# Attention loop: the row maximum ahead of copy and division, scores three pairs ahead, the convolution's head mean ahead of the last modulation chunk

**Profiler page.** The page is one execution under the profiler, slowest core; times in us unless marked ns, Lnnn a source line. Parts: engine busy times, 40 slices in busy tenths (PEclk is TensorE's granted clock), DMA queues, the critical chain, the costliest instruction groups (busy, mean ns, idle before and its releaser), DMA issues.

```text
span 1630.7 us, 25505 instructions
## 1 busy us (share of the span) xinstructions
PE 1325.3 (81%) x11484; PEld 895.3 (55%) x11484; DVE 306.1 (19%) x745; ACT 160.5 (10%) x322; POOL 40.1 (2%) x84
## 2 busy tenths in 40 slices
PE   5996967665565656665655999999999999999998
PEld 4784555333333333333334676888444686888843
DVE  2335241111111111111113022323111101100001
ACT  4113100000000000000001032200001100100000
POOL 1201000000000000000001000000000000000000
PEclk9999999888888898888888999999999999999999
DMA  9949589999999999999999332234223443444441
GB/s 370 383 168 330 219 366 431 432 429 432 432 428 431 433 429 430 432 430 430 432 429 401 106 131 99 102 133 155 103 103 105 153 154 104 158 153 155 155 155 51
DMA packets 86583, 447.31 MB, mean 274 GB/s; under 512 B 3916, under 2 KB 35824, under 8 KB 72064
## 3 DMA queue, kind: packets, MB, share of 16 engines
q1 hardware_dynamic: 84256, 441.20, 67.8%
q10 hardware_dynamic: 1008, 3.74, 0.6%
q0 software_dynamic: 1264, 1.55, 0.4%
HBM read 445.41 MB, written 1.06 MB: 274 GB/s over the span
## 4 chain that ended last, share of the span: by engine, by line
issue 86%; PE 9%; DMA 2%; DVE 1%; POOL 1%; POOLq 0%; ACT 0%; DVEq 0%; SPq 0%
PE PS L1398 3%; PE PS L1384 2%; DMA mem<-in_w_mod 2%; PE PS L1467 2%; PE PS L1331 1%; DVE mem L893 0%; PE PS L1323 0%; PE PS L1569 0%; PE PS L1528 0%; ACT mem L625 0%; DVE mem L903 0%; PE PS L1407 0%; DVE mem L934 0%; PE PS L1437 0%; POOL mem L521 0%
## 5 line engine op out<-in xcount | busy, mean ns | idle before, releaser
L1569 PE MATMUL PS<-mem 128*32 128x192 f32 x4096 | 183.4, 333 | 109.2 <-DMA mem<-in_w_up 55.2
L1577 PE MATMUL PS<-mem 128*32 128x256 f32 x1536 | 143.3, 549 | 125.8 <-DMA mem<-in_w_down 119.9
L1569 PEld LDWEIGHTS PS<-mem 128*32 128x32 f32 x4096 | 138.4, 112 | 157.5 <-issue 68.9
L1612 PE MATMUL PS<-mem 128*128 128x256 f32 (+1 forms) x768 | 172.7, 385 | 0.8 <-DVE mem L1132 0.8
L1577 PEld LDWEIGHTS PS<-mem 128*32 128x32 f32 x1536 | 63.9, 153 | 197.9 <-DMA mem<-in_w_down 130.4
L1612 PEld LDWEIGHTS PS<-mem 128*128 128x128 f32 x768 | 144.9, 190 | 24.9 <-DVE mem L1132 1.2
L1318 PE MATMUL PS<-mem 128*128 128x512 f32 x320 | 139.4, 593 | 1.0 <-DVE mem L1223 1.0
L1882 PE MATMUL PS<-mem 128*128 128x256 f32 x640 | 138.3, 379 | 0.0
L1882 PEld LDWEIGHTS PS<-mem 128*128 128x128 f32 x640 | 121.5, 190 | 16.5
L1318 PEld LDWEIGHTS PS<-mem 128*128 128x128 f32 x320 | 60.2, 190 | 75.2 <-issue 73.5
L1887 PE MATMUL PS<-mem 128*128 128x512 f32 x176 | 75.7, 592 | 0.0
(11 more groups left out here) (296 smaller groups left out, 1066.9 us busy)
## 6 DMA issues: line engine op xcount, KB each, us to landing
mem<-in_w_gate SPq DMA_DIRECT2D x32, 3072.0 KB, 38.0
mem<-in_w_up SPq DMA_DIRECT2D x32, 3072.0 KB, 40.9
mem<-in_w_down SPq DMA_DIRECT2D x32, 3072.0 KB, 38.7
mem<-in_w_in SPq DMA_DIRECT2D x26, 2048.0 KB, 8.6
mem<-in_w_mod SPq DMA_DIRECT2D x12, 2048.0 KB, 16.7
mem<-in_w_ffn_in SPq DMA_DIRECT2D x22, 1024.0 KB, 6.8
mem<-in_w_ffn_out SPq DMA_DIRECT2D x5, 2048.0 KB, 7.9
mem<-in_w_ret_out SPq DMA_DIRECT2D x4, 2048.0 KB, 8.0
```

The lines of the kernel that those rows point to most:

```text
L1569: last = mm(PS[32 * gg:32 * gg + 32, 2 * h + 1, 192 * j:192 * j + 192], xTe[:, h, c, :], w[:, o:o + 192], start=c == 0 and j == 0, stop=c ...
L1577: last = mm(PS[32 * gg:32 * gg + 32, 2 * h, 0:256], hTe[:, h, j, :], slots[:, 3 * h + 2, o:o + 256], start=j == 0, stop=j == JE - 1, skip_ ...
L1612: last = mm(PS[:, bank, off:off + n], w[:, c, col:col + P], rhs(c), start=c == 0, stop=c == KD - 1, skip_group_check=True)
```

**Starting point.**

- median of three runs: 1636.22 us (1635.77 to 1638.15)
- profiled execution: own time: 1632.48 us
- profiled execution: span of the trace: 1630.7 us
- TensorE busy in the whole span: 1325.3 us (81%)
- VectorE / ScalarE busy in the whole span: 306.1 us (19%) / 160.5 us (10%)
- first transposition of the loop starts: 132.07 us
- first row maximum inside the loop starts: 135.05 us
- last pair's transposition starts: 162.94 us
- stretch 148.40 to 153.00 (one pair): TensorE busy 3.15, VectorE 2.93, ScalarE 1.93 us; granted clock 1.00; DMA share 0.98
- stretch 182 to 198 (output projection): TensorE busy 16.00 us; granted clock 1.00; DMA share 0.50

**Computes.**

```python
def attend(q, k, v):
    s = jnp.einsum('bqgrd,bkgd->bgrqk', q, k, preferred_element_type=jnp.float32) * (HEAD_DIM ** -0.5)
    p = jax.nn.softmax(s, axis=-1).astype(v.dtype)
    return jnp.einsum('bgrqk,bkgd->bqgrd', p, v)

def short_conv(gb, gc, u, conv_w):
    v = gc * u
    vp = jnp.pad(v, ((0, 0), (1, 1), (0, 0)))
    y = conv_w[0] * vp[:, :-2] + conv_w[1] * vp[:, 1:-1] + conv_w[2] * vp[:, 2:]
    return gb * y

def merge_out(a, cv, attn_g, conv_g, w_out):
    return jnp.concatenate([head_rms(a, attn_g, N_HEADS), head_rms(cv, conv_g, CONV_HEADS)], axis=-1) @ w_out
...
    x_new = x + gt1 * merge_out(ax, convx, attn_out_g, conv_out_g, w_out)
    hx2 = rms_norm(x_new, norm2_g) * (1.0 + sc2) + sh2
    x_new = x_new + gt2 * hier_moe(hx2, w_group, w_router, w_gate, w_up, w_down)
```

**Patch.** VectorE's order in the loop was: division of pair p+1, copy of pair p, maximum of pair p+2, and at p = 1 the whole product of the convolution. It becomes: maximum of p+2, copy of p, division of p+1, and in each of the first four rounds one quarter of the product. TensorE forms the scores of pair 2 ahead of the loop and, in round p, those of pair p+3. The convolution's head mean moves ahead of the last modulation chunk. `conv_done` counts to four (`CV`) where it counted to one.

```diff
@@ ScalarE
                 if t == 0:
-                    a.wait_ge(S["conv_done"], 1)
+                    a.wait_ge(S["conv_done"], CV)
@@ VectorE
             for p in range(N_PAIRS):
+                if p + 2 < N_PAIRS:
+                    row_max(p + 2)
+                v.wait_ge(S["pT_psum"], p + 1)
+                v.tensor_copy(pT[:, p % 2, 0, :], PS[:, 4, :]).then_inc(S["pT_evac0"], 1)
                 if 1 <= p < N_PAIRS - 1:
                     divided(p + 1)
-                v.wait_ge(S["pT_psum"], p + 1)
-                v.tensor_copy(pT[:, p % 2, 0, :], PS[:, 4, :]).then_inc(S["pT_evac0"], 1)
-                if p + 2 < N_PAIRS:
-                    row_max(p + 2)
-                if p == 1:
+                if p < CV:
                     v.wait_ge(S["convsd_done"], 1)
-                    for m in range(CV):
-                        last = v.scalar_tensor_tensor(mixT[:, CV + m, :], yT[:, m, :], V["conv_out_g"][:, m:m + 1], sqT[:, m, :],
-                                                      ALU.mult, ALU.mult)
-                    last.then_inc(S["conv_done"], 1)
+                    v.scalar_tensor_tensor(mixT[:, CV + p, :], yT[:, p, :], V["conv_out_g"][:, p:p + 1], sqT[:, p, :],
+                                           ALU.mult, ALU.mult).then_inc(S["conv_done"], 1)
@@ TensorE
             conv_blocks(W_U, 2 * CV)
-            for k in range(5, 8):
-                modulate_B(k)
+            modulate_B(5)
+            modulate_B(6)
             pe.wait_ge(S["convsq_done"], 1)
             for b in range(2):
                 last = mm(PS[:, 6 + b, :], K["headmean"], flat(sqT)[:, 512 * b:512 * b + 512], start=True, stop=True)
             last.then_inc(S["convms_psum"], 1)
+            modulate_B(7)
+            scores(2)
             pe.wait_ge(S["modB_rows"], 2)
...
                 if p >= 1:
                     weighted(p - 1)
-                if p + 2 < N_PAIRS:
-                    scores(p + 2)
+                if p + 3 < N_PAIRS:
+                    scores(p + 3)
             head_mean(0)
             pe.wait_ge(w_full[4], 16 * used[4])
-            pe.wait_ge(S["conv_done"], 1)
+            pe.wait_ge(S["conv_done"], CV)
```

**Outcome.** The edit saved 0.77% of the run time.

The changed kernel took 1623.40 us (median of six runs, 1622.36 to 1625.04) against 1636.71 us of the kernel before (six runs, 1631.88 to 1638.21): a ratio of 0.9923 with a 95% interval of 0.991 to 0.9935.

The account below looks back on a forecast made before the run. A chain between VectorE and ScalarE was taken to pace the attention loop, with no engine full. Saving 6.9 us in the loop and 1.5 at the start, 8.4 in all, gave 1628.0 us, range 1625.0 to 1632.0.

Parts of the forecast that it names:

- the sum of 8.4 us: Attention loop and its start: 6.9 us saved over six middle pairs plus some 1.5 us at the start.
- The mechanism: VectorE in the attention loop: its 1.51 us wait for the exponential before the reciprocal goes, as division serves the pair before.
- The round: Attention loop: one pair falls from 4.6 to about 3.45 us; VectorE needs 3.1 to 3.5, TensorE about 3.4 with hand-over.
- The sum over six pairs: Middle of the attention loop: 4.6 to about 3.45 us a pair over six pairs saves 6.9 us.
- The product: VectorE in the loop: the convolution's product, 1.7 us in one lump, is quartered over four pairs, within the 6.9 us.
- The start: Before the loop: scores(2) and head mean no longer stand between modulation and first maximum, some 1.5 us more saved.
- Behind the loop: Output projection and expert stage: TensorE works without a gap, loads start earlier, so the 8.4 us should reach the end whole.
- The way to a slower time: Attention loop: late scores delay the maximum, now ahead of the copy; 0.8 us more over seven pairs, about 1642; slower: 0.03.
- its ring: Attention loop with late scores: copy, transposition, weighting, scores, maximum in series, 0.68 + 1.06 + 1.09 + 1.13 + 1.5, 5.4 us a pair.

**Why the prediction was wrong in size and right in kind.**

The main cause of the outcome: VectorE no longer waits for ScalarE's exponential in every pair. A round of the attention loop went from 4.6 to 3.4 us, and the loop from its first to its last transposition from 30.9 to 21.5 us. With only VectorE's old order put back the loop took 29.6 us and the kernel 1633.46 us, against 1623.40 with the change and 1636.71 before. Most of the rest is the start: with only the convolution's head mean put back behind the last modulation chunk the kernel took 1627.17 us.

The step that failed is the sum of 8.4 us, in the size of its terms: 6.9 us for the loop, 1.5 for the start, and nothing for the stretch behind the loop. From the start of the sixth of the eight modulation chunks to the first expert, the first trace of the kernel before and that of the changed kernel differ by 10.5 us; with a second trace of the unchanged kernel before it is 13.0 us. The medians differ by 13.3.

- The mechanism. The prediction said that the division behind a maximum would belong to the pair before, so the 1.5 us wait goes. The trace shows the reciprocal without idle time. Right.
- The round. It forecast 3.45 us a pair, bound by TensorE's round and VectorE's work; the middle rounds take 3.40. Right.
- The sum over six pairs. It used the 3.45 us of a full round for all six and so had 6.9 us. The first trace of before has 27.7 us from second to last transposition, the changed kernel 19.4: 8.3 us (7.9 with the second trace of before). The last two rounds, without a share of the convolution's product, and the last without a maximum, take 3.0 and 2.9 us. The prediction itself had put VectorE at 3.1 us without the product (its terms 1.5, 1.1 and 0.6 add up to 3.2), and did not use it. Mis-sized by 1.4 us, 1.0 of it in the last two rounds.
- The product. Cut into quarters it is no part of the gain. In the kernel before, its lump of 1.67 us took the place of one wait for the exponential, as the reciprocal behind it shows no idle time, while each quarter in the changed kernel lengthens a round by 0.4 us, 3.4 against 3.0. The lump was not run together with the new order.

```profile
141.04 1.67 DVE L940 SCALAR_TENSOR_TENSOR mem<-mem 128x256 f32<-128x256 f32 x4
142.65 0.17 DVE L900 RECIPROCAL mem<-mem 128x2 f32<-128x2 f32 x1
```

- The start. It forecast 1.5 us, because the scores of pair 2 and the head mean would no longer stand between the modulation and the first maximum. The scores still stand there, at 129.77 us, ahead of the maximum at 131.15; what moved out of the way is the head mean and the transposition of pair 0. From the sixth modulation chunk to the second transposition the first traces differ by 2.3 us (13.8 to 11.5), and by 3.0 us with the second trace of before. With the head mean alone put back behind the last chunk, a 2.57 us gap and matmuls below full clock returned (granted clock 0.81 over 9 us), and the way to the first transposition was 3.5 us longer. Mis-sized by 0.8 us at least.
- Behind the loop. It held that the gain would reach the end whole, and it did: from the first expert to the end both first traces took 1415.0 us. But it took the projection at full clock, as in its one trace, and gave this stretch no share in the gain. In the second trace of the unchanged kernel, TensorE ran at a granted clock of 0.72 for 6 us behind the loop's last waits, and the way from the last transposition to the first expert took 54.9 us, not 52.7; in both traces of the changed kernel it took 52.8. Without the two misses above, 1.4 and 0.8 us, the forecast of 1628.0 would have been 1625.8 us, still inside its range; what is missing from there to 1623.40 is of the size of these 2.1 us. That the usual execution before has them is not shown: the second trace was of an execution 1.9 us above the median.
- The sign of it was in sight: the profiled execution had taken 1632.48 us, 3.7 below the median from which the prediction subtracted.
- The way to a slower time. It said that with late scores, copy, transposition, weighting, scores and maximum would close into a ring. With the scores put back to two pairs ahead they did: rounds of 8 to 9 us and 1652.36 us, more than the 1642 it named, since its ring left out the division and TensorE's clock fell too. It was right that scores three pairs ahead keep the change out of it.

What stays open: why TensorE stood 2.2 to 2.6 us inside the last modulation chunk when small matmuls of three chunks followed each other, and whether the sparse loop alone causes the drop of the clock behind it; the traces agree with it, but no run isolated it.

**What to carry to other kernels.**

- In a loop whose stages lie on different engines, order each engine's work so that what it just started elsewhere is consumed a round later. Moving one engine's order is not enough: here it gained 8 us in the loop with the scores formed a round earlier, and without that the kernel was 16 us slower than before the change.
- Before subtracting from a median, compare the profiled execution's own time with it. Here it was 3.7 us shorter, beside an expected gain of 8.4 us, and a second trace of the same program showed stretches that the first did not have.
- When rounds differ (no maximum or no product at the end), sum them one by one: here the last two rounds alone made 1.0 us of 8.3.

**What the runs showed of the hardware that was not expected.**

Waits of TensorE can cost more than their length. After gaps of 2.5 to 3.2 us, groups of matmuls that take 1.09 us at the level of 2.4 GHz took 1.5 to 1.98 us, near the 1.2 GHz level. With the scores put back to two pairs ahead this held over most rounds of the loop (granted clock 0.76 over 44.8 us). Behind the loop, after a gap of 2.5 us, it came in one of two traces of the kernel before and in the one trace with VectorE's old order put back (granted clock 0.72 over 6 us); in the other trace of the kernel before, the same gap left the clock at 1.00. The Trainium skill, "TensorE: Matmul & The Clock Gate", Part 1, reports only a full and a half rate of the clock gate for the three kernels traced there, and that the number of slow matmuls of one kernel changes from run to run. The traces agree with both: whole groups took 1.09 or 1.98 us, and the same 128 matmuls of one program took 28.75 us in one execution and 30.73 us in another (granted clock 0.83 and 0.66 over 20 us around their start).

Two unchanged executions of the kernel before differed by 6.1 us in span. Of this, 1.7 us lay ahead of the sixth modulation chunk, 2.5 us between it and the first expert, and 2.0 us behind the expert stage. The two profiled executions of the changed kernel took 1620.6 us both; its first six times lay between 1622.36 and 1625.04 us.
